# Hybrid decoder step on eight cores: one gather of forget values in place of sixteen, the last stage's splits without GpSimd, and head sums of squares on 8 rows

## The chip, the cores and the metric

The program runs on all 8 cores of one Trainium2 chip. Cores 0 to 3 are die 0, cores 4 to 7 are die 1. No core exchanges data with another; each core works on its own 520 token columns and reads all weights from memory. The metric is the device time of the slowest core, in microseconds (us).

Engines: PE is TensorE (matmul), DVE is VectorE, ACT is ScalarE, POOL is GpSimd, SP issues the weight loads.

## The reference, cut to what matters

```python
x = x + 0.5 * swiglu_ffn(x, ffn1_norm, ffn1_wg, ffn1_wu, ffn1_wd)
p = rms_norm(x, mix_norm) @ w_in              # one projection: RWKV columns | FoX q, k, v, forget | gates
# RWKV branch: the key of each head (64 channels) is normalised
kk = k * k_k
kk = kk / jnp.maximum(jnp.sqrt(jnp.sum(kk * kk, axis=-1, keepdims=True)), 1e-12)
# FoX branch: q and k of each head are RMS-normalised
k = rms_norm(k.reshape(B, T, N_HEADS_B, HEAD_DIM), fox_k_norm)
plogf = cache_logf[page_table]                # 16 pages of 128 rows, 8 heads, for each of 8 sequences
suffix = lax.cumsum(plogf, axis=1, reverse=True) - plogf
s_past = q @ past_keys * scale + Cn + suffix  # the past keys are gathered by page_table too
merged = jax.nn.sigmoid(g_a) * (y_a @ w_o_a) + jax.nn.sigmoid(g_b) * (y_b @ w_o_b)
x = x + merged @ w_out
x = x + 0.5 * swiglu_ffn(x, ffn2_norm, ffn2_wg, ffn2_wu, ffn2_wd)
```

D_MODEL is 1024, D_FF 2816, 8 heads of 64 in each branch, PAST_LEN 2048. Each core carries 512 prompt columns (of which 64 are its own to finish) and the 8 new tokens of one sampled sequence: 520 columns in all, of which 72 go through the last stage.

## The kernel before, in words

Everything is float32 in and out. A matmul of float32 values is made of three: a weight tile and its input are each split into a high part (a rounded copy) and a low part (the rest), and high*high, low*high and high*low are added in PSUM. Who makes the two parts of a weight tile is the main work of DVE and, in the last stage, of ACT and POOL.

Four stages follow one another on each core.

1. **First feed-forward**, 520 columns. Weight tiles of 512 KB (`wide_raw`) are split on DVE (L229 the high part, L231 the low part) into `wide_hi` and `wide_lo`; PE does 48 matmuls for each (L243 to L245). POOL multiplies the gate (L473), casts, and adds the result into `t_x` (L481). The stage has three parts of 8, 7 and 7 hidden blocks.
2. **Projection**, 520 columns, `w_in`. The order of the work is written out by `project_order()` as a list of steps, which PE, DVE and ACT each walk. The results go through a ring of four PSUM slots: a slot is claimed by PE, read by DVE (L913) or ACT (L1055), and freed. Between the wide tiles stand small steps. `fss` and `kss` are the head sums of squares, made by a 128x128 matrix of ones per head (`p_bsel`, in `by_halves`, L1119), so that each of the 64 rows of a head carries the same sum; then a root on ACT (L1055, L1102), a reciprocal on DVE (L958, L1019) and the multiplication (L959, L1020, L1022). `nar` are narrow tiles (L1136), `la` and `lw` the low-rank terms (also L1119), `past` the running sum of the past forget values (L978, 128 rows of 2048), `g2` is L1159. POOL, in its own list, first copies its core's columns of `t_x` (L873), then makes two index tiles (L876, L877) and issues sixteen indirect transfers for `t_past` (L881), one for each page, each to all 128 rows.
3. **Mix**: the RWKV recurrence (L1304, L1402 and others) and the attention over 2048 gathered past keys (L665) and new ones, woven by a list. `fs_s` is the table of scores; the suffix sums are in it already (`B["past"]`), and DVE adds the key products to them. Constants come in one transfer, `in_c_f`.
4. **Finish**, 72 columns: output matrices, `w_out` and the second feed-forward. It streams 98 tiles of 512 KB through 13 raw slots, 5 high slots and 4 low slots (`Stream`). PE does six matmuls of 512 columns for each (L1824 to L1826, two triples). In the last part, hidden work comes in chunks of 6 tiles, and each chunk has one L2001 and one L1977 on DVE.

Who splits what in the last stage is set by two rules:

```python
def high_by(i):
    return "dve" if i % 4 == 3 else "act"
def low_by(i):
    return "pool" if i % 4 == 1 else "dve"
```

The high part is L1812 on ACT or L1814 on DVE, the low part L1819 on DVE or POOL.

Of the kernel before, what the change touches and what calls it, by code (L numbers as in the profile page):

```python
# [69 lines left out]
PC_COLS = dict(n1=8, n2=8, n3=8, mu=14, w0=4, a0=4, kk=4, ka=4, rk=4, lnw=4, lnb=4, qn=1, kn=1, bf=1, iota=1, row8=1)  # L70
CM_COLS = dict(low=CH, lowy=CH, lev=LEVELS * CH, pairs=CH, eye=CH)
CF_COLS = dict(mask=SEQ, nsel=FT * P, nsels=P, mnew=NT)
# [256 lines left out]
class FirstFfn:  # L329
# [28 lines left out]
    def sync(self, sp):  # L358
# [7 lines left out]
        for part, n in enumerate(UP):  # L366
            ups, downs = self.stages[part]
            for j, (w, _) in enumerate(ups):
                if part or j >= 2:
                    wide.load(sp, w, DK, a["up1"][2 * self.first[part] + j])  # L370
            for j, (w, _) in enumerate(downs):
                wide.load(sp, w, n, a["down1"][part][j])
# [86 lines left out]
    def gpsimd(self, pool):  # L459
# [3 lines left out]
        for part, n in enumerate(UP):  # L463
            ups, downs = self.stages[part]
            if part:
                ring.wait(pool, self.stages[part - 1][1][-1][1])
            for j in range(n):
# [125 lines left out]
class FoxSample:  # L593
# [4 lines left out]
    def __init__(self, ctx, sems, nc, B, M, banks, pages, banks_free):  # L598
# [4 lines left out]
        self.s = B["past"]  # L603
# [54 lines left out]
    def pe_keys(self, pe, j):  # L658
        g = j // 4
        if j % 4 == 0 and g:  # L660
            pe.wait_ge(self.s_ev, g)
        keys = self.slot(pe, j)
        for f in range(FT):
            out = self.ring[g % 2][self.rows(f), j % 4 * PAGE:j % 4 * PAGE + PAGE]
            mm = self.nc.tensor.matmul(out, self.q[:, f], keys[:, f * PAGE:f * PAGE + PAGE], start=True, stop=True)  # L665
        mm.then_inc(self.kv_used, 1)

    def dve_scores(self, dve, g):
# [6 lines left out]
        else:  # L675
            s = self.s[:, 512 * (g - 1):512 * g]
            dve.wait_ge(self.kv_used, 4 * g)
            nc.vector.tensor_tensor(s, self.ring[(g - 1) % 2], s, ALU.add).then_inc(self.s_ev, 1)
# [87 lines left out]
def project_order():  # L766
# [13 lines left out]
    head += wide(FV0 + 1) + one("qss") + wide(FV0 + 2) + one("query") + wide(FV0 + 3)  # L780
# [7 lines left out]
    for f in range(FT):  # L788
        rw += one("la", f) + wide(V0 + f) + (one("key_norm", f - 1) if f else []) + one("kss", f)
    for i in range(FT):  # L790
        rw += one("nar", R0 + i, 1.7)
        if i == 0:
            rw += one("key_norm", FT - 1)
# [4 lines left out]
def project_plan(ring, wide):  # L798

    order, G, W, loads = project_order(), {}, {}, []  # L800
    for kind, n in [("wide", (w, PARTS - 1)) for w in range(2)] + order:
        if kind == "first":
            G["norm"], = ring.take(1)
        if kind not in ("wide", "nar", "fss", "qss", "lw", "la", "kss", "g2", "rk") or kind == "wide" and n[1] < PARTS - 1:
# [9 lines left out]
def project(ctx, sems, nc, ring, wide, plan, C, x, total, rs, sq, xs, before, a, o, B, store):  # L814
# [7 lines left out]
    roots = sb("roots", [P, 2, TOK])  # L822
# [6 lines left out]
    table, index8 = sb("table", [P, PAGES], I32), sb("index8", [P, PAGES], I32)  # L829
# [8 lines left out]
    v_link, p_link = sem("v_link"), sem("p_link")  # L838
    lw_mixed, tanh_done, kraw, squared, rooted = sem("lw_mixed"), sem("tanh_done"), sem("kraw"), sem("squared"), sem("rooted")
    kk_normed, k_normed, clamped = sem("kk_normed"), sem("k_normed"), sem("clamped")  # L840
# [8 lines left out]

    def sync(sp):  # L850
        sp.dma_start(table[:], a["table"]).then_inc(table_in, 16)
        sp.dma_start(bsel[:], a["bsel"]).then_inc(bsel_in, 16)
        for j, (w, src) in enumerate(plan["loads"]):
# [7 lines left out]
        sp.wait_ge(k_normed, FT)  # L861
# [8 lines left out]
    def gpsimd(pool):  # L870
# [4 lines left out]
        pool.wait_ge(table_in, 16)  # L875
        nc.gpsimd.tensor_scalar(B["index"], table[:], float(P), par("iota"), ALU.mult, ALU.add)  # L876
        link(nc.gpsimd.tensor_scalar(index8[:], table[:], float(NH), par("row8"), ALU.mult, ALU.add))  # L877
        nc.gpsimd.memset(past[:, 0:1], 0.0).then_inc(past_zeroed, 1)
# [25 lines left out]
        pool.wait_ge(past_in, 16 * PAGES)  # L904

    def vector(dve):
# [31 lines left out]
        for kind, n in order:  # L938
# [15 lines left out]
            if kind == "fss":  # L954

                dve.wait_ge(rooted, n + 1)
                k = pw[:, FK0 + n]
                link(nc.vector.reciprocal(roots[:, n % 2], roots[:, n % 2]))  # L958
                nc.vector.scalar_tensor_tensor(k, k, par("kn"), roots[:, n % 2], ALU.mult, ALU.mult).then_inc(k_normed, 1)  # L959
# [14 lines left out]
            if kind == "past":  # L974

                dve.wait_ge(past_in, 16 * PAGES)
                dve.wait_ge(past_zeroed, 1)
                link(nc.vector.tensor_tensor_scan(past[:, 0:PAST], ones(P, PAST), past[:, 0:PAST], 0.0, ALU.mult, ALU.add))  # L978
# [29 lines left out]
            if kind == "kss":  # L1008
# [3 lines left out]
                if n >= 2:  # L1012
                    dve.wait_ge(kk_normed, n - 1)
                ins = nc.vector.tensor_scalar(halves(roots[:, n % 2]), ring.wide(t), 1e-24, None, ALU.max)
                ring.read(ins, t)
            if kind == "key_norm":

                dve.wait_ge(rooted, FT + n + 1)
                link(nc.vector.reciprocal(roots[:, n % 2], roots[:, n % 2]))  # L1019
                link(nc.vector.tensor_tensor(kk[:, n], kk[:, n], roots[:, n % 2], ALU.mult))  # L1020
                dve.nop().then_inc(kk_normed, 1)
                link(nc.vector.scalar_tensor_tensor(kka[:, n], kk[:, n], -1.0, kka[:, n], ALU.mult, ALU.mult))  # L1022
            if kind == "mids":
# [1280 lines left out]
```

## Time and profile before

| | us |
|---|---|
| time, median of 3 runs | 1007.33 (1005.3 to 1009.58) |
| time of the profiled execution | 1005.15 |
| span of its slowest core (6) | 1003.2 |
| spans of die 0 (cores 0 to 3) | 979.4, 971.6, 976.7, 973.1 |
| spans of die 1 (cores 4 to 7) | 998.1, 1001.9, 1003.2, 1001.7 |
| PE busy on core 6 | 866.5 (86%) |
| DVE busy | 599.6 (60%) |
| POOL busy | 304.4 (30%) |
| ACT busy | 229.3 (23%) |
| memory read | 113.83 MB |

The profiled execution's own time is 2.0 above the span of its slowest core. Busy shares are over all four stages. On core 6 these are 0 to 408 (feed-forward), 408 to 591 (projection), 591 to 811 (mix) and 811 to 1003 (finish). On core 0 they are 0 to 408, 408 to 575, 575 to 789 and 789 to 979. PEclk is the TensorE clock granted, as a share of 2.4 GHz.

### The profile page before, as it was taken

What the parts mean: (1) busy time and instruction counts of PE and PEld (TensorE: products, weight loads), DVE (VectorE), ACT (ScalarE), POOL (GpSimd) and SP (SyncE); (2) the same over time, 40 slices, a digit from 0 to 9 for tenths busy, and PEclk for the clock granted to TensorE, in tenths of its full rate; (3) what the DMA queues carried; (4) which work ended last, traced back from release to release, by engine and by line L of the source; (5) the groups of instructions that cost most, each with busy time, mean ns of one, the idle gap of its engine ahead of it and who ended that gap; (6) DMA issues with size and microseconds to landing.
All of it is one profiled execution on the core that took longest, in us unless ns stands there. A gap on an engine that the chain in (4) does not pass through costs nothing. (4 is left out here: it accounts for less than half of the span.)

```text
span 1003.2 us, 18135 instructions; the slowest of 8 cores (971.6 to 1003.2 us)
## 1 busy us (share of the span) xinstructions
PE 866.5 (86%) x7886; PEld 764.5 (76%) x7886; DVE 599.6 (60%) x797; ACT 229.3 (23%) x342; POOL 304.4 (30%) x211
## 2 busy tenths in 40 slices
PE   2999999999999999678998647888878777879997
PEld 2999999999999999578998634776667644545554
DVE  5645445444554458267878744636455268769996
ACT  4100010000100013111212322112121154355543
POOL 5344423444235442710004320000311133324342
PEclk9999999999999999879999855868778977778888
DMA  8132232222332224223221033000321279868990
GB/s 254 64 104 87 85 105 85 93 87 74 106 105 86 91 80 137 75 73 126 85 85 54 1 85 129 7 1 2 107 65 43 65 219 344 282 194 287 306 319 21
DMA packets 34918, 115.86 MB, mean 115 GB/s; under 512 B 5768, under 2 KB 6664, under 8 KB 34840
## 3 DMA queue, kind: packets, MB, share of 16 engines
q1 hardware_dynamic: 31624, 105.24, 32.6%
q0 software_dynamic: 3072, 9.44, 3.2%
q8 instruction: 62, 1.02, 0.4%
q14 instruction: 16, 0.13, 0.0%
q10 hardware_dynamic: 144, 0.04, 0.0%
HBM read 113.83 MB, written 0.87 MB: 114 GB/s over the span
## 5 line engine op out<-in xcount | busy, mean ns | idle before, releaser
L243 PE MATMUL ring<-t_x_high,wide_hi 128*128 128x260 f32 x992 | 286.2, 289 | 40.7 <-DVE wide_lo L231 40.7
L245 PE MATMUL ring<-t_x_high,wide_lo 128*128 128x260 f32 x992 | 283.3, 286 | 0.0
L244 PE MATMUL ring<-t_x_low,wide_hi 128*128 128x260 f32 x992 | 283.0, 285 | 0.0
L243 PEld LDWEIGHTS ring<-t_x_high,wide_hi 128*128 128x128 f32 x992 | 190.5, 192 | 42.6 <-DVE wide_lo L231 23.2
L244 PEld LDWEIGHTS ring<-t_x_low,wide_hi 128*128 128x128 f32 x992 | 190.2, 192 | 0.3
L245 PEld LDWEIGHTS ring<-t_x_high,wide_lo 128*128 128x128 f32 x992 | 190.1, 192 | 0.0
L231 DVE TENSOR_TENSOR wide_lo<-wide_raw,wide_hi 128x1024 fp32r<-128x1024 f32 (+1 forms) x86 | 139.1, 1617 | 3.0
L229 DVE CAST wide_hi<-wide_raw 128x1024 fp32r<-128x1024 f32 (+1 forms) x86 | 60.3, 701 | 78.6 <-PE ring L245 56.0
L244 PE MATMUL ring<-f_hl,wide_hi 128*128 128x260 f32 x352 | 99.4, 282 | 0.0
L245 PE MATMUL ring<-f_hh,wide_lo 128*128 128x260 f32 x352 | 99.4, 282 | 0.0
L243 PE MATMUL ring<-f_hh,wide_hi 128*128 128x260 f32 x352 | 99.4, 282 | 0.0
L1819 DVE TENSOR_TENSOR stream_lo<-stream_raw,stream_hi 128x1024 fp32r<-128x1024 f32 x43 | 69.3, 1637 | 13.3 <-PE e_bank L1826 11.4
L473 POOL TENSOR_TENSOR f_gate<-f_gate,t_rs 128x520 f32<-128x520 f32 x22 | 48.5, 2206 | 82.5 <-ACT f_gate L391 82.5
L245 PEld LDWEIGHTS ring<-f_hh,wide_lo 128*128 128x128 f32 x352 | 66.3, 188 | 0.0
L243 PEld LDWEIGHTS ring<-f_hh,wide_hi 128*128 128x128 f32 x352 | 66.2, 188 | 0.0
L244 PEld LDWEIGHTS ring<-f_hl,wide_hi 128*128 128x128 f32 x352 | 66.2, 188 | 0.0
L1819 POOL TENSOR_TENSOR stream_lo<-stream_raw,stream_hi 128x1024 fp32r<-128x1024 f32 x15 | 42.0, 2797 | 71.9 <-PE e_bank L1826 39.6
L391 ACT ACTIVATE f_gate<-f_gate 128x520 f32<-128x520 f32 x22 | 14.1, 641 | 210.9 <-DVE f_gate L420 210.9
L481 POOL TENSOR_TENSOR t_x<-f_y,t_x 128x520 f32<-128x520 f32 x24 | 32.4, 1349 | 88.4 <-ACT f_y L399 88.4
L1819 DVE TENSOR_TENSOR stream_lo<-stream_raw_early,stream_hi 128x1024 fp32r<-128x1024 f32 x30 | 52.1, 1758 | 8.8 <-PE e_bank L1826 4.4
L420 DVE TENSOR_TENSOR f_up<-ring,f_gate 128x520 f32<-128x520 f32 x22 | 15.4, 700 | 67.4 <-PE ring L245 64.0
L1402 PE MATMUL m_bank<-rw_x,rw_ng 64*64 64x64 f32 (+1 forms) x672 | 32.0, 249 | 23.5 <-DVE rw_x L1389 22.8
(322 smaller groups left out, 1445.9 us busy)
## 6 DMA issues: line engine op xcount, KB each, us to landing
wide_raw<-in_up SPq DMA_DIRECT2D x44, 512.0 KB, 3.4
stream_raw<-in_up SPq DMA_DIRECT2D x28, 512.0 KB, 7.5
wide_raw<-in_w_in SPq DMA_DIRECT2D x27, 512.0 KB, 3.4
stream_raw_early<-in_up SPq DMA_DIRECT2D x16, 512.0 KB, 6.2
wide_raw<-in_down SPq DMA_DIRECT2D x16, 448.0 KB, 3.3
stream_raw<-in_down SPq DMA_DIRECT2D x13, 512.0 KB, 7.2
stream_raw_early<-in_down SPq DMA_DIRECT2D x9, 512.0 KB, 6.2
wide_raw<-in_down SPq DMA_DIRECT2D x8, 512.0 KB, 3.4
```

The lines of the kernel that those rows point to most:

```text
L229: self.nc.vector.tensor_copy(hi, raw).then_inc(self.rounded, 1)
L231: self.nc.vector.tensor_tensor(lo, raw, hi.bitcast(F32), ALU.subtract).then_inc(self.split_done, 1)
L243: self.nc.tensor.matmul(out, wh, hi[:, k, c], start=k == 0, stop=False)
L244: self.nc.tensor.matmul(out, wh, lo[:, k, c], start=False, stop=False)
L245: return self.nc.tensor.matmul(out, wl, hi[:, k, c], start=False, stop=k == kn - 1)
L391: nc.scalar.activation(buf, buf, ACT.Silu).then_inc(self.gated, 1)
L420: ring.read(self.nc.vector.tensor_tensor(halves(out), ring.wide(t), halves(by), ALU.mult), t)
L473: nc.gpsimd.tensor_tensor(gate, gate, self.rs, ALU.mult).then_inc(self.gate_ready, 1)
L481: nc.gpsimd.tensor_tensor(self.x[:, j], self.y[:, s % 2], self.x[:, j], ALU.add).then_inc(self.y_added, 1)
L1402: mm = self.nc.tensor.matmul(self.bank[u][c.rows, f * CH:f * CH + w], weights, moving, start=True, stop=True)
L1819: ops.tensor_tensor(lo, raw, hi.bitcast(F32), ALU.subtract).then_inc(self.low[who], 1)
```

## The change

Three things are changed, and a few hang on them.

**Gather.** The sixteen transfers become one: 128 rows are now 16 pages times 8 heads, each with 128 values (`rows`, from a new input `page_head`). The running sum goes over 129 columns and not 2048 (`past`), a matmul with one column (`pages`, matrix `tri`) gives what the later pages add, ACT copies it to `carry`, and DVE adds it (`carry`). The gather and its index tiles move from the start of the projection into the first feed-forward, ahead of its second part on POOL. As the sums no longer lie in the layout of the scores, PE adds them there by 16 matmuls with a selection matrix (`psels`, 512 columns more in `in_c_f`), and DVE copies where it added.

**Head sums.** A head sum goes to one row of 32 (`head_sum`, 32 output rows), all four key blocks of FoX in one PSUM slot, RWKV's in two. The root and the reciprocal are on 64 rows of 260 columns: one for FoX, two for RWKV. A second matmul (`head_spread`) spreads the result back to 128 rows in PSUM, and DVE multiplies from there. The steps are `fsum`, `ksum` (sum, root, reciprocal) and `fss`, `kss` (spread, multiply).

**Splits.** In the last stage ACT makes every high part and DVE every low part; POOL does nothing there.

```diff
-    head += one("fss", 0) + one("fss", 1) + one("fox_square", 2) + one("fox_square", 3) + wide(FF0)
-    head += one("fss", 2) + one("fss", 3)
+    head += one("fox_square", 2) + one("fox_square", 3) + wide(FF0) + one("fsum")
     for i in range(FT):
         head += one("nar", FQ0 + i)
+    for f in range(FT):
+        head += one("fss", f)
...
-        rw += one("la", f) + wide(V0 + f) + (one("key_norm", f - 1) if f else []) + one("kss", f)
+        rw += one("la", f) + wide(V0 + f)
+        if f == 2:
+            rw += one("kss", 0) + one("kss", 1)
+        if f % 2:
+            rw += one("ksum", f // 2)
...
+    def gather_past(pool):
...
+        link(nc.gpsimd.tensor_scalar(rows[:], page_head[:], float(NH), par("head"), ALU.mult, ALU.add))
+        nc.gpsimd.memset(past[:, 0:1], 0.0).then_inc(past_zeroed, 1)
+        nc.gpsimd.indirect_dma_start(past[:, 1:1 + PAGE], None, a["logf"], bass.IndirectOffsetOnAxis(rows[:, 0:1], 0))\
+            .then_inc(past_in, 16)
...
-        for j in range(PAGES):
-            at = index8[:, PAGES - 1 - j:PAGES - j]
-            nc.gpsimd.indirect_dma_start(past[:, 1 + j * PAGE:1 + j * PAGE + PAGE], None, a["logf"],
-                                         bass.IndirectOffsetOnAxis(at, 0)).then_inc(past_in, 16)
...
+            if kind in ("fsum", "ksum"):
...
+                for f in at:
+                    for half in range(2):
+                        mm = nc.tensor.matmul(ring.flat(t, HALF)[half * QROWS:half * QROWS + QROWS], head_sum(f),
+                                              squares[f][:, half * HALF:half * HALF + HALF], start=f == at[0], stop=f == at[-1])
...
+                for half in range(2):
+                    mm = nc.tensor.matmul(ring.half(t, half), head_spread(n, half), root_of[half * QROWS:half * QROWS + QROWS],
+                                          start=True, stop=True)
...
+        for m in range(4) if j % 4 == 0 else ():
+            r = slice(QROWS * g, QROWS * g + QROWS)
+            self.nc.tensor.matmul(self.ring[g % 2][:, m * PAGE:m * PAGE + PAGE], self.M["psels"][r, m * P:m * P + P],
+                                  self.past[r, 0:PAGE], start=m == 0, stop=False, skip_group_check=True)
...
-            for i in range(stream.n):
-                stream.split("pool", pool, nc.gpsimd, i)
...
+            for name, n in walk(lambda i: stream.split_low(dve, i)):
...
+            for name, n in walk(lambda i: stream.split_high(act, i)):
```

Three places show how the order of the instructions moves. The first is DVE at the head sums of FoX, before the change: `p_roots` is the root, L229 and L231 at the end are the splits of the next two wide tiles.

```order
L913 TENSOR_TENSOR t_pw<-ring,t_rs 128x520
L958 RECIPROCAL p_roots<-p_roots 128x520
L959 SCALAR_TENSOR_TENSOR t_pw<-t_pw,t_params,p_roots 128x520
L958 RECIPROCAL p_roots<-p_roots 128x520
L959 SCALAR_TENSOR_TENSOR t_pw<-t_pw,t_params,p_roots 128x520
L913 TENSOR_TENSOR t_pw<-ring,t_rs 128x520
L958 RECIPROCAL p_roots<-p_roots 128x520
L959 SCALAR_TENSOR_TENSOR t_pw<-t_pw,t_params,p_roots 128x520
L958 RECIPROCAL p_roots<-p_roots 128x520
L959 SCALAR_TENSOR_TENSOR t_pw<-t_pw,t_params,p_roots 128x520
L229 CAST wide_hi<-wide_raw 128x1024
L231 TENSOR_TENSOR wide_lo<-wide_raw,wide_hi 128x1024
```

The same place after the change (L940 is what L913 was, L988 is the one reciprocal, L985 the multiplication with the spread result in PSUM):

```order
L940 TENSOR_TENSOR t_pw<-ring,t_rs 128x520 x2
L988 RECIPROCAL p_froot<-p_froot 64x260
L229 CAST wide_hi<-wide_raw 128x1024
L231 TENSOR_TENSOR wide_lo<-wide_raw,wide_hi 128x1024
L229 CAST wide_hi<-wide_raw 128x1024
L231 TENSOR_TENSOR wide_lo<-wide_raw,wide_hi 128x1024
L985 SCALAR_TENSOR_TENSOR t_pw<-t_pw,t_params,ring 128x520 x4
```

The splits now stand right behind one short reciprocal, and the four multiplications behind the splits. The second place is PE there, after the change (L1185 sums, L1172 narrow tiles, L1193 spreads, L243 the next wide tile):

```order
L1185 MATMUL ring<-t_sq,p_heads 32x260 x4
L1185 MATMUL ring<-f_gate,p_heads 32x260 x4
L1172 MATMUL ring<-p_hn,wide_raw 128x73 x32
L1193 MATMUL ring<-p_froot,p_heads 128x260 x8
L243 MATMUL ring<-t_x_high,wide_hi 128x260
```

Before, 16 matmuls of L1119 stood there in two groups, one ahead of the wide tile FF0 and one behind it; now 8 short ones come behind it and 8 more behind the narrow tiles. The third place is POOL in the first feed-forward, after the change: L485 is the last addition of its first part, L477 the first gate of the second.

```order
L485 TENSOR_TENSOR t_x<-f_y,t_x 128x520 x8
L880 TENSOR_SCALAR t_index<-p_table,t_params 128x16
L881 TENSOR_SCALAR p_rows<-p_page_head,t_params 128x1
L882 MEMSET t_past 128x1
L883 DMA t_past<-in_logf,p_rows 128x128
L477 TENSOR_TENSOR f_gate<-f_gate,t_rs 128x520
```

These four rows stood, with x16 at the transfer, behind the copy of `t_x` at the start of the projection, ahead of everything that POOL does there.

## Rows read from the trace of the kernel before

**Rows 1.** Spans and granted clocks of the cores and dies

```profile
core 6: 1003.2 us, clock 0.884
...
die 0 (median of its cores): 974.9 us, clock 0.918
die 1 (median of its cores): 1001.8 us, clock 0.893
```

**Rows 2.** Timeline of core 6, start of the projection: DVE, PE, POOL

```profile
431.47 0.69 DVE L229 CAST wide_hi<-wide_raw 128x1024 fp32r<-128x1024 f32 x1 [22.62 <-remote]
...
433.48 0.59 PE L243 MATMUL ring<-t_x_high,wide_hi 128*128 128x260 f32 x1 [13.36 <-DVE wide_lo L231]
...
409.24 1.16 POOL L881 DMA_INDIRECT t_past<-in_logf,p_index  x1 [0.16 <-issue]
```

**Rows 3.** Core 6 there: us, busy PE PEld DVE ACT POOL, clock, DMA share, GB/s

```profile
408.00:434.00 26.00, 12.64 (x95) 12.17 (x95) 3.35 (x5) 0.69 (x1) 16.51 (x18) 0.76 0.16 49
```

**Rows 4.** The same place on core 0, PE

```profile
418.91 0.39 PE L243 MATMUL ring<-t_x_high,wide_hi 128*128 128x260 f32 x1 [0.55 <-DVE wide_lo L231]
```

**Rows 5.** Groups of core 6, 408 to 591: busy, mean ns, idle before

```profile
L958 DVE RECIPROCAL p_roots<-p_roots 128x520 f32<-128x520 f32 x4 | 13.6, 3397 | 0.9 <-ACTq L1076 0.9
...
L1119 PE MATMUL ring<-t_sq,p_bsel 128*128 128x260 f32 x32 | 9.2, 423 | 9.5 <-issue 9.5
...
L983 DVE RECIPROCAL p_nroots<-p_nroots 128x288 f32<-128x288 f32 x1 | 2.0, 1953 | 0.0
```

**Rows 6.** Timeline of PE, core 6, waits around the head sums

```profile
455.70 7.26 PE L1136 MATMUL ring<-p_hn,wide_raw 128*128 128x73 f32 x64
467.35 0.58 PE L243 MATMUL ring<-t_x_high,wide_hi 128*128 128x260 f32 x1 [4.39 <-DVE wide_lo L231]
...
557.13 2.07 PE L1119 MATMUL ring<-t_sq,p_bsel 128*128 128x260 f32 x4 [5.67 <-issue]
```

**Rows 7.** Core 6, mix: DVE's wait for constants; a group of 16 small matmuls

```profile
599.00 0.19 DVE L1278 TENSOR_TENSOR rw_cc<-t_cum,t_mid 128x32 f32<-128x32 f32 x1 [7.02 <-DMA m_fox_consts<-in_c_f]
...
L709 PE MATMUL m_bank<-m_ident,t_past 128*128 128x128 f32 x16 | 3.3, 345 | 0.2 <-DVE t_past L696 0.2
```

**Rows 8.** Groups of core 6, 811 to 1003

```profile
L1819 DVE TENSOR_TENSOR stream_lo<-stream_raw,stream_hi 128x1024 fp32r<-128x1024 f32 x43 | 69.3, 1637 | 13.3 <-PE e_bank L1826 11.4 <-ACT stream_hi L1812 1.5
...
L1812 ACT ACTIVATE stream_hi<-stream_raw 128x1024 fp32r<-128x1024 f32 x44 | 46.3, 1058 | 24.2 <-PE e_bank L1826 17.0 <-PE e_acc L1826 6.0 <-DMA stream_raw<-in_w_gate 1.0
L1819 POOL TENSOR_TENSOR stream_lo<-stream_raw,stream_hi 128x1024 fp32r<-128x1024 f32 x15 | 42.0, 2797 | 71.9 <-PE e_bank L1826 39.6 <-PE e_acc L1826 17.4 <-ACT stream_hi L1812 15.0
```

**Rows 9.** Timeline of DVE, core 6: two splits, one split, two chunk ends

```profile
943.68 4.57 DVE L1819 TENSOR_TENSOR stream_lo<-stream_raw_early,stream_hi 128x1024 fp32r<-128x1024 f32 x2
948.17 1.21 DVE L1819 TENSOR_TENSOR stream_lo<-stream_raw,stream_hi 128x1024 fp32r<-128x1024 f32 x1
949.31 0.41 DVE L2001 TENSOR_TENSOR e_hid<-e_bank,e_gate 72x256 f32<-72x256 f32 x1
...
969.45 0.41 DVE L2001 TENSOR_TENSOR e_hid<-e_bank,e_gate 72x256 f32<-72x256 f32 x1
```

**Rows 10.** Core 6, 811 to 1003: what PE waited for (total, times, longest)

```profile
PE e_bank L1824 <- DVE stream_lo L1819: 7.7, 2, 7.0
```

**Rows 11.** Timeline of PE, core 6: two matmuls of the finish, twelve apart

```profile
943.42 0.43 PE L1824 MATMUL e_bank<-stream_hi,e_hn_hi 128*72 128x512 f32 x1
...
946.57 0.43 PE L1824 MATMUL e_bank<-stream_hi,e_hn_hi 128*72 128x512 f32 x1
```

**Rows 12.** Timeline of PE, core 0: two matmuls of the finish, twelve apart

```profile
905.62 0.40 PE L1826 MATMUL e_acc<-stream_hi,e_hid_lo 128*72 128x512 f32 x1
...
908.39 0.40 PE L1826 MATMUL e_bank<-stream_hi,e_hn_lo 128*72 128x512 f32 x1
```

**Rows 13.** Core 0 by stretch, the columns of rows 3

```profile
0.00:408.00 408.00, 386.79 (x3191) 385.80 (x3192) 216.49 (x212) 53.42 (x83) 166.01 (x107) 1.00 0.33 104
900.00:920.00 20.00, 17.20 (x76) 10.08 (x75) 18.99 (x16) 9.98 (x14) 8.43 (x3) 1.00 0.94 306
```

More of the change, by code:

```diff
@@ L466, in gpsimd @@
                 ring.wait(pool, self.stages[part - 1][1][-1][1])
+            if part == 1:
+                gather(pool)
             for j in range(n):
@@ L664, in pe_keys @@
             out = self.ring[g % 2][self.rows(f), j % 4 * PAGE:j % 4 * PAGE + PAGE]
-            mm = self.nc.tensor.matmul(out, self.q[:, f], keys[:, f * PAGE:f * PAGE + PAGE], start=True, stop=True)
+            mm = self.nc.tensor.matmul(out, self.q[:, f], keys[:, f * PAGE:f * PAGE + PAGE],
+                                       start=False, stop=True, skip_group_check=True)
         mm.then_inc(self.kv_used, 1)
@@ L803, in project_plan @@
             G["norm"], = ring.take(1)
[L804 removed]
+        if kind not in ("wide", "nar", "fsum", "ksum", "fss", "qss", "pages", "lw", "la", "kss", "g2", "rk") or kind == "wide" and n[1] < PARTS - 1:
             continue
@@ L860, in sync @@
         store(sp, o["v"], pw[:, FV0:FV0 + FT, own])
-        sp.wait_ge(k_normed, FT)
+        for f in range(FT):
+            freed(sp, ("fss", f))
         store(sp, o["k"], pw[:, FK0:FK0 + FT, own])
@@ L954, in vector @@
             if kind == "fss":
[L956 to L959, printed above, removed]
+                k, t = halves(pw[:, FK0 + n]), G["fss", n]
+                ring.wait(dve, t)
+                ring.read(nc.vector.scalar_tensor_tensor(k, k, par("kn"), ring.wide(t), ALU.mult, ALU.mult), t)
+            if kind == "fsum":
+                dve.wait_ge(rooted, 1)
+                nc.vector.reciprocal(froot[:], froot[:]).then_inc(inverted, 1)
             if kind == "forget" and n == 0:
@@ L1057, in square @@
         def square(n, src):
-            if n >= 2:
-                ring.wait(act, G["fss", n - 2] if n - 2 < FT else G["kss", n - 2 - FT])
-            nc.scalar.activation(sq[:, n % 2], src, ACT.Square).then_inc(squared, 1)
+            if n >= FT:
+                ring.wait(act, G["fsum", None])
+            nc.scalar.activation(squares[n % FT], src, ACT.Square).then_inc(squared, 1)
         for kind, n in order:
@@ L1070, in scalar @@
                 square(n, pw[:, FK0 + n])
-            if kind == "fss":
-                if n >= 2:
-                    act.wait_ge(k_normed, n - 1)
-                out(("fss", n), halves(roots[:, n % 2]), ring.wide(G["fss", n]), ACT.Sqrt, scale=1.0 / DH, bias=C["eps"])
-                freed(act, ("fss", n))
+            if kind == "fsum":
+                out(("fsum", n), froot[:], ring.flat(G["fsum", n], HALF, rows=2 * QROWS), ACT.Sqrt, scale=1.0 / DH,
+                    bias=C["eps"][0:2 * QROWS])
+                freed(act, ("fsum", n))
                 act.nop().then_inc(rooted, 1)
@@ L1085, in scalar @@
                 nc.scalar.activation(nsq[:], pn[:, FQ0:FQ0 + FT, 1:NARX], ACT.Square).then_inc(q_squared, 1)
+            if kind == "pages":
+                out(("pages", n), carry[:], ring.flat(G["pages", n], 1))
+                freed(act, ("pages", n))
+                act.nop().then_inc(carried, 1)
             if kind == "qss":
@@ L1780, in take @@
         return list(range(self.n - n, self.n))
[L1782 to L1792 removed]
     def wait_low(self, eng, i):
[L1795 to L1796 removed]
+        eng.wait_ge(self.low, i + 1)
     def load(self, sp, i, src):
@@ L2197, in constants @@
     ident, bsel = f(s == t), f(s // DH == t // DH)
+    row = np.arange(QROWS)[None, :]
+    heads = np.concatenate([f(row == 2 * i + s // DH) for i in range(FT)]
+                           + [f((s % QROWS == 2 * i + t // DH) & (s < 2 * QROWS)) for i in range(FT)], 1)
     r, q = s % CH, np.arange(CH)[None, :]
```

162 lines of the change are left out of this document (86 added, 76 removed).

## The prediction, before the changed kernel was run

> **What bounds the kernel now.** I read four views, in this order: the spans of the cores, the timeline where the stages meet, the groups of each stage, and the timeline of the last stage.
>
> The spans [rows 1] show two groups of cores. Die 0 takes 974.9 us, die 1 1001.8, and core 6 ends last at 1003.2. The first feed-forward takes 408 us on both dies, with PE busy 386.8 of it at clock 1.00 [rows 13]: PE bounds it, and nothing in the change touches PE there.
>
> The dies part at the start of the projection. There PE of core 6 stands still for 13.36 us, waiting for DVE's low part, and DVE itself stood 22.62 us for something that the trace calls remote [rows 2]. At the same place PE of core 0 waits 0.55 [rows 4]. What runs meanwhile on POOL are the sixteen gathers; the first stands at 409.24 [rows 2], and POOL is busy 16.51 of the 26 us in which core 6 moves 49 GB/s [rows 3]. The other cores of die 1 show the same kind of wait. So this stall is the first item.
>
> In the projection PE waits in two sorts of places [rows 6]. At 467.35 it waits 4.39 for a low part, since DVE had three reciprocals of 3.40 us among its work ahead of the splits. Before the head sums of RWKV (L1119) it waits 9.5 in all [rows 5], 5.67 at once [rows 6]: the square or the free PSUM slot is late, behind reciprocals again.
>
> In the finish the chunk of six tiles is the unit. Two chunks of core 6 take 969.45 - 949.31 = 20.14, so 10.07 each [rows 9]. On core 0, where the clock is 1.00, DVE is busy 18.99 of 20 us and PE 17.20 [rows 13]: DVE bounds it. On core 6 PE is as full as DVE: twelve matmuls take 946.57 - 943.42 = 3.15, 0.2625 each [rows 11], against 2.77 or 0.231 on core 0 [rows 12].
>
> **The gather.** Removed: fifteen transfers, and all of them from the start of the projection. Core 6 is rid of the 13.36 wait and DVE takes up its splits as on core 0. The one transfer left stands in the first feed-forward, where POOL is busy 166 of 408 us [rows 13]; its index work and one issue of 1.16 [rows 2] go into that idle time. Queued behind it on POOL are the gate multiplications of the second part, so if the transfer's table loads were late, PE would wait there; they are loaded behind the first part's tiles, with the DMA share at 0.33 [rows 13], so I take 0. If one gather stalls the loads as a sixteenth of what sixteen do, it costs 0.8. Term: -13.4; the bounds are -13.4 and 0 (the stall has another cause).
>
> **The head sums.** DVE loses eight reciprocals of 3.40 [rows 5], four at L958 and four as long at L1019, 27.2 us. It gains three of 260 columns. From 520 columns in 3.397 and 288 in 1.953 [rows 5] a column costs 6.2 ns, so 260 take 1.78, three 5.3. DVE is 21.9 lighter, and the running sum over the past shrinks from 2048 to 129 columns besides. PE trades 32 matmuls of L1119, 9.2 us [rows 5], for 16 sums and 16 spreads of the same length: the same 9.2, or about half if the two halves run side by side in different rows of the array. What counts is PE's waits: 4.39 goes, since the splits now stand behind one short reciprocal; the 9.5 before the RWKV sums goes, since the sums are asked for after a later tile. Together -13.9. The new chain (sum, root, reciprocal, spread) has the 32 narrow matmuls over it, which take half of 7.26 or more (the record joins two sets) [rows 6]; reciprocal and root are 1.78 and some 1.6, about even. For waits that come back there and at the last narrow tiles I put +2. Term: -12, with bounds -10 (some cover gone) and -17 (halves side by side).
>
> The Trainium skill (TensorEngine Tiling (Array Packing), Key Properties) says that different tiles of the array can load and multiply in parallel. By that the -17 end would be the right one. No row here has these forms.
>
> **The mix.** Added are 16 matmuls of 128 columns ahead of the keys. The nearest row is a group of 16, 3.3 us [rows 7]; at half clock twice that. Some fall into PE's waits. And the constants grow from 1160 to 1672 columns, 262 KB; DVE waits 7.02 for them already [rows 7], so at 300 GB/s [rows 13] 0.9 more is on the path. Term: +5, bounds +2 and +8.
>
> **The finish.** Each low part on DVE takes 1.21 when POOL is idle; two beside a POOL split took 4.57, 2.28 each [rows 9]; the mean is 1.637 [rows 8]. POOL's own take 2.80 [rows 8]. With POOL out I take 1.21. A chunk then costs DVE 6 x 1.21 + 0.7 = 8.0, ACT 6 x 1.06 = 6.3 [rows 8] and its other work, about 7, and PE at full clock 36 x 0.231 + 0.4 = 8.7. PE bounds it: (10.07 - 8.7) x 11 chunks = -15. The transfers are the next floor: with all 13 slots full at the start 53 tiles of 0.524 MB remain, at 306/0.94 = 326 GB/s [rows 13] 85 us, and 8 for the last tile's way out: 93, against 11 x 8.7 = 96. It just does not bind; at 300 GB/s it would give 101, or -10. The stretch before the chunks has one wait of 7.0 for a low part [rows 10]; shorter splits take some of it: -3, bounds 0 and -5.
>
> **Sum.** -13.4 - 12 + 5 - 3 - 15 = -38.4. Against the profiled execution's own 1005.15 that is 966.8; the median of the runs stands 2.2 above, so 969.
>
> **Rivals.**
>
> *The low clock becomes the bound.* Core 6, whose mean granted clock is 0.884 [rows 1], takes 0.2625 per matmul; its PE needs 36 x 0.2625 + 0.4 = 9.85 per chunk, already nearly the 10.07. If that core keeps it, the chunks give only 0.2 x 11 = -2.5 and the sum is -26: 981. For it: rows 11. Against it: core 0 holds 1.00 in the same stretch [rows 13], and held it through the feed-forward, where PE is fuller. The Trainium skill (TensorE: Matmul & The Clock Gate, Part 1) says that a peak-current limiter holds a die at 13/16 of the clock once three of its cores run dense matmuls. By that rule every core would be at 0.81 in the finish; rows 11 agree, rows 13 do not.
>
> *The stall stays*, as it is not the gathers that hold the loads but the other die's copy of something else: -25 and 982. Against it: it begins and ends with them.
>
> *Both*: -12.5, 995.
>
> *Slower.* The short split of 1.21 might not be POOL's absence but where the tile lies or how the DMA writes it. If every low part cost 2.28, a chunk would cost 6 x 2.28 + 0.7 = 14.4 and eleven would add 47; with -13.4, -12 and +5 that is +27, or 1034. The finish is slower from 1.56 per split on ((10.07 - 0.7) / 6). The kernel is slower when the eleven chunks lose the 20.4 of the other terms, 1.85 each, so from 1.87 per split on. Rows 9 speak against it: 1.21 and 2.28 stand side by side in the same chunk.
>
> *It doesn't do what it says*: the projection's waits move to PSUM slots, as the ring has only four and each spread holds one until DVE multiplies, and the loads bound the chunks. Then nothing but the stall is won, less the mix: -8 and 999.
>
> **How the numbers follow.** Forecast 0.50; low clock 0.25; stall stays 0.12; both 0.05; little left 0.04; slower 0.04. The likeliest case by itself reaches from 959 (bounds -17, +2, -5, with the chunks at -15) to 982 (-10, +8, 0, -10); both ends together are unlikely. The range runs from 955, for the spread of the runs, to 988, to take in the low clock and the stall. A measurement of this kernel can tell about 0.5%, 5 us, from no change. Faster by more than that 0.94, within it 0.02, slower 0.04.
>
> **What would show it.** In the changed profile: no remote wait of DVE around 420, and dies nearer by 13 us; DVE's reciprocals in the projection of 1.8 and no PE wait of 4.39; the rest of the projection 145 us long from 421 on core 6, where it was 157 from 434; low parts of 1.2 throughout the finish; chunks of 8.7 at clock 1.00, or of 9.85 at 0.81. The mix longer by 5. I am wrong if the low parts stay above 1.56, if the chunks stay at 10 with DVE idle (then the loads bound them), or if PE waits for PSUM slots at the spreads.

## The result, and the profile after

The changed kernel takes 954.4 us (median of 4 runs, 948.37 to 958.86), the one before 1006.32 in the same job: a ratio of 0.948, 95% interval 0.9399 to 0.956. Forecast was 969, with a range from 955 to 988, so the time lies just below the range. The gain is 52 us where the sum said 38.4. The slowest cores of the two profiled executions differ by 46.1 (1003.2 and 957.1), as the mix of core 7 took 231.5 us. An experiment is given without an interval where nearly all executions of the kernel before beside it had one die over 1% longer than the other, and is then read by its stretches.

The spans and clocks after, to be read against [rows 1]:

```profile
core 7: 957.1 us, clock 0.918
...
die 0 (median of its cores): 937.7 us, clock 0.925
die 1 (median of its cores): 945.9 us, clock 0.923
```

The dies stood 26.9 us apart and now stand 8.2 apart. To see where the time went I measured four stretches on every core, by the first and last matmul of each on the timeline: the projection (first tile to the last head product), the mix (to the first streamed tile), the first part of the finish, and the chunks. Means over the four cores of a die, in us, from one profiled execution of each kernel:

```
                    projection     mix            first part     chunks
                    die 0  die 1   die 0  die 1   die 0  die 1   die 0  die 1
before              170.5  184.1   210.4  223.2   74.7   74.4    110.7  111.3
after               148.0  148.8   213.6  224.5   69.7   69.8     95.4   95.5
forecast (die 1)           -25.4          +5             -3             -15
measured (die 1)           -35.3          +1.3           -4.6           -15.8
```

Of the -35.3, 13.6 is the difference between the dies before, the stall. So the head sums gave about -21.7 where -12 was forecast, and the mix cost 3 to 4 less than forecast. These two make most of the miss.

**The start of the projection.** The stall of [rows 2] is gone. This is core 7's GpSimd in the first feed-forward, where the gather now stands (start, length, engine, line, operation, and the idle time ahead in brackets):

```profile
162.16 1.31 POOL L485 TENSOR_TENSOR t_x<-f_y,t_x 128x520 f32<-128x520 f32 x1 [4.44 <-ACT f_y L401]
163.46 1.23 POOL L880 TENSOR_SCALAR t_index<-p_table,t_params 128x16 int32<-128x16 int32 x1
164.78 0.27 POOL L881 TENSOR_SCALAR p_rows<-p_page_head,t_params 128x1 int32<-128x1 int32 x1
...
165.37 1.17 POOL L883 DMA_INDIRECT t_past<-in_logf,p_rows  x1 [0.17 <-issue]
168.69 2.26 POOL L477 TENSOR_TENSOR f_gate<-f_gate,t_rs 128x520 f32<-128x520 f32 x1 [2.14 <-ACT f_gate L393]
```

After the gather GpSimd still idles 2.14 us until ScalarE has the gate: the gather costs nothing there. And at the place of [rows 2, 4], PE of core 7 resumes as core 0 did:

```profile
421.79 0.39 PE L243 MATMUL ring<-t_x_high,wide_hi 128*128 128x260 f32 x1 [0.56 <-DVE wide_lo L231]
```

**The projection.** Core 0 never had the stall, so it shows the head sums alone. The waits of its PE, before and then after (total, times, longest):

```profile
PE ring L1119 <- issue: 6.7, 3, 3.2
PE ring L243 <- DVE wide_lo L231: 4.9, 2, 4.4
PE ring L1159 <- ACT t_pn L1105: 3.7, 1, 3.7
PE ring L1136 <- issue: 1.5, 1, 1.5
PE ring L1152 <- ACT p_nsq L1085: 1.3, 1, 1.3
```

```profile
PE ring L1213 <- ACT t_pn L1141: 3.7, 1, 3.7
PE ring L1206 <- ACT p_nsq L1117: 1.2, 1, 1.2
PE ring L243 <- DVE wide_lo L231: 0.6, 1, 0.6
```

12.6 us of waiting are gone: 6.7, 4.4 and 1.5. But the stretch is 21.6 shorter (169.6 to 148.0). The rest is in the clock that TensorE was granted. The rows are core 0 by stretch, the columns of [rows 3], before and after:

```profile
419.00:575.00 156.00, 137.39 (x988) 132.14 (x988) 122.38 (x185) 39.09 (x58) 31.82 (x38) 0.89 0.23 70
```

```profile
421.00:555.00 134.00, 128.47 (x1022) 121.95 (x1022) 94.35 (x179) 30.59 (x50) 25.21 (x30) 0.98 0.23 78
```

PE is busy 8.9 us less, with no less to compute, and the granted clock went from 0.89 to 0.98. Before, the work right behind such a wait took about twice its time. TensorE had stood 2.94 us here:

```profile
541.49 2.07 PE L1119 MATMUL ring<-t_sq,p_bsel 128*128 128x260 f32 x4 [2.94 <-issue]
543.36 1.94 PE L1119 MATMUL ring<-t_pw,p_lora 128*128 128x260 f32 x4
544.73 0.79 PE L243 MATMUL ring<-t_x_high,wide_hi 128*128 128x260 f32 x1
```

The same four low-rank matmuls take 1.14 after, with no wait ahead of them:

```profile
528.39 1.15 PE L1193 MATMUL ring<-p_kroot,p_heads 32*128 32x260 f32 x8
529.47 1.14 PE L1155 MATMUL ring<-t_pw,p_lora 128*128 128x260 f32 x4
```

The granted clock of the two places (the column behind POOL) is 0.50, which is 1.2 GHz, before, and 1.00, which is 2.4 GHz, after:

```profile
541.50:546.50 5.00, 5.00 (x15) 4.23 (x16) 4.93 (x4) 1.20 (x1) 3.33 (x6) 0.50 0.02 3
```

```profile
528.00:533.00 5.00, 5.00 (x38) 4.35 (x38) 4.83 (x7) 2.33 (x3) 4.75 (x4) 1.00 0.02 3
```

**The reciprocals and the head products**, groups of core 0:

```profile
L1055 DVE RECIPROCAL p_kroot<-p_kroot 64x260 f32<-64x260 f32 x2 | 3.5, 1770 | 1.0 <-ACT p_kroot L1138 1.0
L1193 PE MATMUL ring<-p_kroot,p_heads 32*128 32x260 f32 x16 | 2.3, 404 | 0.0
L1185 PE MATMUL ring<-t_sq,p_heads 128*32 128x260 f32 x16 | 2.1, 388 | 0.0
...
L988 DVE RECIPROCAL p_froot<-p_froot 64x260 f32<-64x260 f32 x1 | 1.8, 1770 | 1.7 <-ACTq L1108 1.7
```

The 1.78 read off two rows in the prediction is 1.77. The four groups of sums and spreads together take 8.5 us for 64 records. Each of these float32 matmuls leaves two records in the trace. Before, 16 matmuls left the 32 records of L1119. At the head sums of FoX it was 8 matmuls with 16 records, and the 16 matmuls named for that place in the section on the change are these records. Now there are 32 matmuls and 64 records, so the matmuls doubled. The prediction set 32 records against 32 matmuls and took them for the same work. Where the clock was full, four records of L1119 took 1.04, or 0.26 each, and 32 would take 8.3. Now eight records pass in 1.15, or 0.14 each, while each still lasts about 0.4: two halves run in the time of one. The Trainium skill (TensorEngine Tiling (Array Packing), Key Properties) says that different tiles can load and multiply in parallel; the trace agrees with these two figures. Running side by side thus pays back the doubled number, and saves nothing beyond that.

**The finish**, core 7's low parts and core 0's chunks:

```profile
L1855 DVE TENSOR_TENSOR stream_lo<-stream_raw,stream_hi 128x1024 fp32r<-128x1024 f32 x58 | 68.0, 1220 | 12.1 <-ACT stream_hi L1848 8.7 <-PE e_bank L1863 3.5
...
L1848 ACT ACTIVATE stream_hi<-stream_raw 128x1024 fp32r<-128x1024 f32 x58 | 58.3, 1052 | 6.6 <-PE e_bank L1863 6.3 <-ACT e_root L2047 0.2
```

```profile
860.95 0.42 DVE L2033 TENSOR_TENSOR e_hid<-e_bank,e_gate 72x256 f32<-72x256 f32 x1
...
928.61 0.42 DVE L2033 TENSOR_TENSOR e_hid<-e_bank,e_gate 72x256 f32<-72x256 f32 x1 [0.44 <-ACT e_gate L2073]
```

Every low part takes 1.220 where the mean was 1.637 [rows 8]. Eight chunks take 928.61 - 860.95 = 67.66, 8.46 each; 8.7 was forecast. PE now bounds it:

```profile
870.00:890.00 20.00, 20.00 (x92) 12.29 (x90) 17.68 (x20) 16.03 (x20) 0.00 (x0) 1.00 1.00 339
```

PE is busy 20.00 of 20 us, against 17.20 in [rows 13]; the DMA share is 1.00 at 339 GB/s. Six tiles of 0.524 MB in 8.46 us are 372 GB/s, so PE uses more than arrives, and lives in part on the slots that were filled ahead. All eight cores have chunks of 8.45 or 8.46: the low clock of core 6 [rows 11] did not come back in this execution. They also show 0.94 to 1.00 from 845 to 935, where core 6 had 0.81 before:

```profile
890.00:990.00 100.00, 96.33 (x378) 59.20 (x377) 90.52 (x79) 52.61 (x67) 41.38 (x15) 0.81 0.81 261
```

### The profile page after: what moved, and what is told of

Read it like the earlier page. It is cut to its first block and busy times, and to the rows that moved or that the text cites. A ratio compares the mean times of both kernels' runs of the same rounds, so it can differ in the third digit from the quotient of the medians.

```text
span 957.1 us, 18233 instructions; the slowest of 8 cores (928.4 to 957.1 us)
## 1 busy us (share of the span) xinstructions
PE 851.1 (89%) x7952; PEld 751.1 (78%) x7952; DVE 548.1 (57%) x792; ACT 241.0 (25%) x358; POOL 223.3 (23%) x171
## 3 DMA queue, kind: packets, MB, share of 16 engines
q0 software_dynamic: 2592, 8.46, 3.0%
## 5 line engine op out<-in xcount | busy, mean ns | idle before, releaser
L243 PE MATMUL ring<-t_x_high,wide_hi 128*128 128x260 f32 x992 | 284.2, 286 | 24.3 <-DVE wide_lo L231 24.3
L243 PEld LDWEIGHTS ring<-t_x_high,wide_hi 128*128 128x128 f32 x992 | 188.7, 190 | 26.3 <-issue 20.3
L231 DVE TENSOR_TENSOR wide_lo<-wide_raw,wide_hi 128x1024 fp32r<-128x1024 f32 (+1 forms) x86 | 138.1, 1605 | 3.0
L243 PE MATMUL ring<-f_hh,wide_hi 128*128 128x260 f32 x352 | 99.4, 282 | 0.0
L229 DVE CAST wide_hi<-wide_raw 128x1024 fp32r<-128x1024 f32 (+1 forms) x86 | 60.3, 701 | 66.3 <-PE ring L245 66.3
L477 POOL TENSOR_TENSOR f_gate<-f_gate,t_rs 128x520 f32<-128x520 f32 x22 | 48.6, 2209 | 78.6 <-ACT f_gate L393 78.6
L243 PEld LDWEIGHTS ring<-f_hh,wide_hi 128*128 128x128 f32 x352 | 66.2, 188 | 0.0
L1848 ACT ACTIVATE stream_hi<-stream_raw 128x1024 fp32r<-128x1024 f32 x58 | 58.3, 1052 | 6.6 <-PE e_bank L1863 6.3
L485 POOL TENSOR_TENSOR t_x<-f_y,t_x 128x520 f32<-128x520 f32 x24 | 32.3, 1344 | 88.5 <-ACT f_y L401 88.5
L1456 PEld LDWEIGHTS m_bank<-rw_x,rw_ng 64*64 64x64 f32 (+1 forms) x672 | 28.2, 158 | 30.5 <-issue 28.4
```

Of the source, the lines that this page charges most:

```text
L229: self.nc.vector.tensor_copy(hi, raw).then_inc(self.rounded, 1)
L231: self.nc.vector.tensor_tensor(lo, raw, hi.bitcast(F32), ALU.subtract).then_inc(self.split_done, 1)
L243: self.nc.tensor.matmul(out, wh, hi[:, k, c], start=k == 0, stop=False)
L477: nc.gpsimd.tensor_tensor(gate, gate, self.rs, ALU.mult).then_inc(self.gate_ready, 1)
L1456: mm = self.nc.tensor.matmul(self.bank[u][c.rows, f * CH:f * CH + w], weights, moving, start=True, stop=True)
L1848: self.nc.scalar.activation(self.hi[:, i % HIGH_DEPTH], self.slots[i % STREAM_DEPTH], ACT.Copy).then_inc(self.high, 1)
```

## The experiments

There are ten kernels. They ran in three jobs, each on a chip of its own, and the kernel before ran beside them at 1011.5 (first four), 1005.7 (next four) and 1007.4 (last two). The stretches are means over cores, as above. The die that has the stall is not always die 1: in the first and the last of these jobs it was die 0. It is called the stalled die below, also where a kernel has no stall.

**moved.** The kernel before, with all sixteen gathers in the first feed-forward:

```diff
             if part:
                 ring.wait(pool, self.stages[part - 1][1][-1][1])
+            if part == 1:
+                gather(pool)
```

> The kernel before, with its sixteen gathers moved into the first feed-forward, ahead of its second part on GpSimd; nothing else. If it is the place that costs (the gathers compete with the loads that open the projection), the 13.4 us wait of die 1 disappears there, dies 0 and 1 are nearly equal to the end of the projection, and the time is 992 to 995. Sixteen gathers take 20 us on GpSimd where 5.3 are free, so a wait of up to 15 us may come at the second part; if that happens on both dies, the time is 1005 or more and the number of gathers counts, not only the place. If the stall has another cause, the wait stays at the start of the projection and the time is 1006.

Measured: 1009.9 (1004.84 to 1012.26), no gain. The projection takes 169.7 on every core, on both dies: the stall there is gone. But it starts at 417.3 in place of 403.6, on both dies. On core 5 (die 1) GpSimd gets to the gates of the second part late, VectorE waits 16.87 for its gate, and TensorE for VectorE:

```profile
184.12 0.95 POOL L866 DMA_INDIRECT t_past<-in_logf,p_index  x1 [0.27 <-issue]
185.10 1.29 POOL L477 TENSOR_TENSOR f_gate<-f_gate,t_rs 128x520 f32<-128x520 f32 x1
186.47 0.70 DVE L422 TENSOR_TENSOR f_up<-ring,f_gate 128x520 f32<-128x520 f32 x1 [16.87 <-POOL f_gate L477]
189.38 0.58 PE L243 MATMUL ring<-t_x_high,wide_hi 128*128 128x260 f32 x1 [10.89 <-DVE wide_lo L231]
```

PE waits 10.89 there. On die 0 the disturbance of one die has moved along as well: from 164 to 186 the matmuls of its cores come late 3 to 7 times with no releaser in the trace, those of die 1 never. On core 3, one of them:

```profile
181.16 0.38 PE L245 MATMUL ring<-t_x_high,wide_lo 128*128 128x260 f32 x1 [2.54 <-issue]
```

So the gathers cause the stall: moving sixteen only moves the loss to where their 20 us of issue have no cover either. That the number counts is shown by the next run.

**one_late.** The changed kernel, with its one gather back at the start of the projection:

```diff
-            if part == 1:
-                gather(pool)
...
         nc.gpsimd.tensor_copy(B["x_own"], x[:, :, own]).then_inc(x_own_in, 1)
+        gather_past(pool)
```

> The changed kernel, with its one gather back at the start of the projection. If the number of gathers makes the stall, it costs a sixteenth, 1 us or less, and the time stays at 954. If any software transfer there holds the loads of die 1, the wait of 13 us is back on cores 4 to 7 only and the time is about 967.

Measured: 951.11 (948.2 to 952.53), projection 148.3 on the stalled die and 148.0 on the other. The place is worth nothing that shows once there is one gather.

**heads_split.** The changed kernel without the gather part; the sixteen gathers stand where they stood.

```diff
+        for j in range(PAGES):
+            at = index8[:, PAGES - 1 - j:PAGES - j]
+            nc.gpsimd.indirect_dma_start(past[:, 1 + j * PAGE:1 + j * PAGE + PAGE], None, a["logf"],
+                                         bass.IndirectOffsetOnAxis(at, 0)).then_inc(past_in, 16)
```

> The changed kernel without its gather part: the sixteen gathers, the sum over 2048 columns and the scores as before; head sums and splits as changed. The stall of 13.4 us is back on die 1, the 16 selection matmuls are gone. If the stall is the price of the gathers and the mix gained nothing, the time is 954 + 13.4 - 3 = 964 to 967. The projection of die 0, from the first projection matmul to its last head product, then takes 148 us as in the changed kernel if the head sums alone made it shorter, or about 152 if the shorter running sum (4.4 us of VectorE) had a part in it.

Measured: 964.95 (959.86 to 987.83). The projection takes 148.7 on the other die, where the changed kernel has 148.0, and 162.3 on the stalled one. So the stall costs 13.6 again, and the 21.8 between 170.5 and 148.7 are the head sums; the long running sum over 2048 columns costs 0.7 at most. A mix without the selection matmuls took 210.5 on the other die and 221.0 on the stalled one (means of before, moved, heads_split and split), with them 212.4 and 223.0 (after, one_late, long_recips, pool_low and pool_dummy): +1.9 and +2.0, where +5 was forecast. Single cores differ by more than that, and so do the kernels' means: on the other die they run from 209.5 to 212.0 without and from 211.2 to 213.6 with the matmuls. That the mix got longer by about 2 rests on the means over 16 and 20 cores alone; that it is less than 5 is clear.

**split.** The kernel before, with only the splits changed:

```diff
-            for i in range(stream.n):
-                stream.split("pool", pool, nc.gpsimd, i)
...
-            for name, n in walk(lambda i: stream.split("dve", dve, nc.vector, i)):
+            for name, n in walk(lambda i: stream.split_low(dve, i)):
```

> The kernel before with only the last stage's splits changed: ScalarE makes every high part, VectorE every low part, GpSimd none. Low parts of 1.22 us, chunks of 8.45 us as in the changed kernel against 10.15, the stretch before the chunks 4 us shorter: 1006 - 19 - 4 = 983 to 986. The rival, that the chunks got short because the cores reached the last stage earlier or at another clock, gives chunks near 10 and 1005.

Measured: 986.65 (984.14 to 990.83); chunks of 8.46, 95.3 for all of them, first part 69.9. The term stands by itself and does not need the others.

**long_recips.** The changed kernel with VectorE's time put back on a spare tile:

```diff
                 dve.wait_ge(rooted, 1)
+                for _ in range(3):
+                    link(nc.vector.reciprocal(scr[:], scr[:]))
...
                 dve.wait_ge(rooted, n + 2)
+                for _ in range(2):
+                    link(nc.vector.reciprocal(scr[:], scr[:]))
```

> The changed kernel with seven reciprocals of 128x520 (3.40 us each) on a spare tile added on VectorE where the old ones stood: three ahead of the FoX reciprocal, two ahead of each RWKV one. VectorE's work in the projection is then about that of before (22 us more), the head sums stay on 8 rows. Theory A: the projection got 21.9 us shorter because VectorE's shorter queue took away TensorE's waits and, with each wait, a stretch at half clock behind it; then waits of 3 to 5 us come back, the matmuls behind them take twice their time again, and the projection takes 160 to 168 us where it took 148. Theory B: it got shorter because the head sums run side by side on TensorE; then it stays within 148 to 152.

Measured: 982.31 (981.54 to 985.87), ratio to the kernel before 0.9753 (0.9699 to 0.9807), and the projection 178.5, 30 longer than 148. Theory A holds, and by more than its range. The waits of PE on core 0:

```profile
PE ring L1199 <- DVE p_kroot L1061: 11.5, 2, 5.9
PE ring L1199 <- DVE p_froot L992: 5.4, 1, 5.4
```

```profile
542.51 2.10 PE L1199 MATMUL ring<-p_kroot,p_heads 32*128 32x260 f32 x8 [5.57 <-DVE p_kroot L1061]
544.54 2.10 PE L1161 MATMUL ring<-t_pw,p_lora 128*128 128x260 f32 x4
```

The new waits are 17 us on core 0, and its projection is 29.6 longer (177.6 against 148.0). The remaining 12.7 are the matmuls behind the waits: the same eight spreads take 2.10 where they took 1.15, the low-rank product 2.10 where it took 1.14. One reason for the excess over the range: here the reciprocals stand on the chain between sum and spread, where the old ones stood beside a wide tile. For the same reason the run shows what waits of this kind cost, but does not part the shorter reciprocals from the new order of the steps: how much of the -21.7 each of the two gave is open.

**pool_low.** ScalarE makes all high parts, GpSimd again every fourth low part:

```diff
+    def low_by(i):
+        return "pool" if i % 4 == 1 else "dve"
```

> The changed kernel with GpSimd making every fourth low part again; ScalarE still makes all high parts. If GpSimd's share beside VectorE is what lengthened the low parts, they rise to 2.2 and more beside it, but VectorE has only 4.5 of 6 to make: chunks between 8.45 and 10, with waits of TensorE for a low part, time 958 to 972. If the gain came from ScalarE taking all high parts instead, the chunks stay at 8.45 and the time at 954.

Measured: 962.97 (962.32 to 965.38), ratio 0.9562 (0.9509 to 0.9615), chunks of 9.32 to 9.49 for 8.46, and the first part 74.3. Of the 1.7 us per chunk, taking the high parts from VectorE gives about 0.8 and taking GpSimd out then gives the other 0.9.

**pool_dummy.** GpSimd does 25 subtractions that nobody needs:

```diff
+            for k in range(25):
+                pool.wait_ge(p_spare, k + 1)
+                pool.wait_ge(stream.used, 4 * k + 1)
+                nc.gpsimd.tensor_tensor(spare[:], spare[:], spare[:], ALU.subtract).then_inc(p_spare, 1)
```

> The changed kernel with GpSimd doing 25 subtractions of 128x1024 on a spare tile during the last stage, one for every four tiles, needed by nobody. If a two-operand operation on GpSimd slows the VectorE operation that stands beside it, some low parts rise from 1.22 to over 2 us, one in four to two in four, a chunk then costs VectorE about 8.0 + 1.5 to 3 us, and chunks grow towards 9 to 10; the time is 955 to 970. If the old low parts were long for another reason, nothing moves: 1.22, 8.45, 954.

Measured: 967.82 (964.58 to 969.68), ratio 0.9618 (0.9563 to 0.9673), chunks of 9.43. VectorE has the same work as in the changed kernel, and core 7's group reads

```profile
L1855 DVE TENSOR_TENSOR stream_lo<-stream_raw,stream_hi 128x1024 fp32r<-128x1024 f32 x54 | 84.5, 1611 | 4.6 <-PE e_bank L1863 2.4 <-ACT stream_hi L1848 2.2
```

with a mean of 1.61 for 1.22. A two-operand operation on GpSimd slows the one beside it on VectorE whatever it is for. The Trainium skill (SBUF — State Buffer, Who interferes with whom) says that VectorE and GpSimd share a port pair as an exclusive lock, and that a VectorE instruction with two inputs in SBUF contends for it with a GpSimd instruction that reads SBUF. The trace agrees: of the 98 low parts of core 7, 22 take 1.75 to 2.92 us, all of them beside an operation of GpSimd, and every other one takes 1.21 to 1.23. Not each one that overlaps is slowed: 34 that do are among the short ones.

**keep_lg.** This run takes on three waits that the changed kernel has left. Of its changes, two loads and the new order of the steps are shown:

```diff
-            sp.dma_start(bsel[:], a["bsel"]).then_inc(sel_in, 16)
-            sp.dma_start(ident[:], a["ident"]).then_inc(sel_in, 16)
...
+            rw += one("kss", 2) + one("kss", 3) + one("nar", LG0, 1.7)
+        if i == 2:
+            rw += one("lg_mix")
```

> The changed kernel with three small moves. The identity and the matrix of ones stay in memory from the projection on, so the finish does not load them again (TensorE waits 7.4 us there for e_ident). In the mix only the attention steps wait for the large constants (VectorE waits 8.1 us for them). The narrow tile of the gate is made before the last two, and its sigmoid ahead of the last mixing (TensorE waits 3.7 us for it). If all three waits end last where they stand: 15 us less, 940. If what is waited for next (the streamed tiles in the finish, the Gram matrices in the mix) is only a little behind, 4 to 8 less: 946 to 950.

Measured: 943.35 (941.66 to 943.72, and one of 958.96), ratio 0.9369 (0.9301 to 0.9437), the fastest with all its work in it, and between its two forecasts. The projection takes 146.2 for 148.4, the mix 214.6 for 219.0; the finish is unchanged. The projection and the mix are means over all eight cores. The wait for the constants moved from VectorE to PE (core 7):

```profile
PE m_bank L1363 <- DMA m_fox_consts<-in_c_f: 7.8, 1, 7.8
```

The two intervals, against 0.948 (0.9399 to 0.956) for the changed kernel, overlap, but the shares of the stretches agree with a gain of 6 to 7 us, and the medians show 11.

**keep_all.** The recurrence's constants are kept too, and PE waits for the attention's at their first reader:

```diff
-            sp.dma_start(consts[:], a["c_m"]).then_inc(consts_in, 16)
+        sp.dma_start(B["keep_cm"], a["c_m"]).then_inc(B["keep_in"], 16)
```

> As the run before (matrices kept, gate tile earlier), with the recurrence's constants (c_m) kept in memory from the projection too, and TensorE waiting for the attention's constants only at the first step that reads them. In the run before, TensorE waited 7.8 us at the first turn of the mix and VectorE 3.3. If nothing else stands behind this wait, 5 to 7 us less: 936 to 939. If the wait for the attention's constants comes back at the first scores, which stand 4 us later, 0 to 3 us less: 940 to 943.

Measured: 945.63 (944.27 to 946.33), above both forecasts. The mix shrank again, to 210.5 in the mean and 203.2 on the other die, but the time did not follow: the stalled die's mix is 217.9, and the slowest core sets the time.

**few_gathers.** This run looks at what makes the mix of one die longer. It leaves out 26 of the 32 gathers of past keys and values, so its output is not the reference's:

```diff
+            pool.nop().then_inc(self.kv_left, 1)
+            return
```

> The changed kernel with 26 of the 32 gathers of past keys and values left out (the attention then uses six pages over and over, so its output is not the reference's). In every run one die's mix is 10 to 13 us longer than the other's, the same die that showed the stall at the sixteen gathers. If the software transfers hold VectorE and ScalarE there too, both dies now take the 210 us of the faster one or less. If it is another cause, the clock or the shape of the streams, the dies still stand 10 us apart.

Measured: 939.35 in one run. The mix is 209.5 on die 0 and 212.6 on die 1, 3 us apart where all other kernels have 8 to 15, and it is die 0, the stalled one of this job, that is now the shorter. So in this one execution most of what sets the dies apart in the mix goes with the 26 gathers. Whether it is their issue that holds the engines, or the data that they bring, was not measured.

## Why the prediction was right or wrong

**What bounds the kernel, and the stall: right.** The wait of 13.36 was the gathers' and is gone; the stretches of before and heads_split put it at 13.6. That one wait of core 6 came so near to the mean of the die is in part luck: on core 5 the longest such wait was 5.3, and its projection was as long (185.6 and 183.7). How the gathers hold one die stays open. That one gather is free in the feed-forward held too. The rival "the stall stays" fell.

**The head sums: the step that failed.** It said "What counts is PE's waits: 4.39 goes [...] the 9.5 before the RWKV sums goes", put +2 for waits that come back, and got -12. The waits went as said, 12.6 on core 0, and only small ones came back. What the term put at nothing, without a reason, is the stretch behind a wait: the matmuls there run at the lower level of the clock, 1.2 GHz, for some microseconds (2.07 for 1.04, and 7.22 for 6.10 of a wide tile). That was 9 us on core 0. The term was -21.7 on die 1. The rows for it stood in the trace of before: a granted clock of 0.89 over the projection of core 0, and in [rows 6] four records of L1119 that take 2.07 right behind a wait of 5.67. A second step was wrong and did no harm: the matmuls of the head sums doubled, and that two halves run side by side pays this back. It was to give the -17 end, and gave nothing; -21.7 lies beyond that end for another reason.

**The mix: sign right, size too large.** +5 was made of 3.3 to 6.6 for the matmuls and 0.9 for the constants. The matmuls keep PE busy for 5.5 on core 6. The wait for the longer constants is 5.3 to 8.1 on the cores of die 1, where it was 6.8 to 8.7, so the 0.9 does not show. On the path 1.3 to 2.0 arrive. That the rest falls into PE's waits, the cover that the prediction named and did not count, is likely but not shown.

**The finish: right.** -4.6 and -15.8 for -3 and -15. Low parts of 1.22 as read off [rows 9]; pool_dummy shows the mechanism. The low clock, the main rival at 0.25, did not show in any profiled execution with GpSimd idle, 8.45 to 8.54 per chunk (means of eight) on all cores. Whether it comes in others is open: in the run of heads_split that took 987.83, two cores had a mean clock of 0.874, and no trace tells in which stage. The Trainium skill (TensorE: Matmul & The Clock Gate, Part 1) says that a peak-current limiter holds a whole die at 13/16 of the clock once three of its cores run dense matmuls. The traces after do not agree, and of die 1 before only half does: cores 6 and 7 had 0.81 from 890 to 990, cores 4 and 5 had 1.00:

```profile
890.00:990.00 100.00, 86.89 (x381) 51.41 (x379) 95.67 (x82) 51.16 (x66) 39.31 (x16) 1.00 0.76 252
```

This row is core 4's. Its chunks took 10.15 in the mean and those of core 6 10.07, so before the change the low clock cost nothing there.

**The slower side** (short splits for another reason) fell with pool_dummy and split.

Terms by size on die 1: -13.6, -21.7, +1.3, -4.6, -15.8, in sum -54.4 in the means of die 1, against -52 by the medians.

## What to carry to other kernels

Price a wait of TensorE with the slow stretch behind it: look at the granted clock and at the matmuls' mean right after the wait, not only at the idle column. The clock column of a short window right behind the wait tells it best. Before moving work to an idle GpSimd, look at what VectorE does at that moment, since the help can cost the helped engine more than it takes off. And when a transfer's issue is to be hidden, compare its total issue time with the free stretch: one of 1.2 us fits where sixteen fit in neither of the two places tried.

## What the runs showed of the hardware

- While sixteen indirect transfers are issued in a row (20 us) at the start of the projection, VectorE of one die's cores stands for 19 to 24 us and the projection of that die takes 13.6 longer; the other die is left alone. It was die 1 in the trace of before and die 0 in those of heads_split and split. The mix of one die is 8 to 15 us longer than the other's, and 3 with 26 of its 32 gathers left out.
- Right behind waits of TensorE of 2.94 us (before) and 5.57 us (long_recips), the granted clock was 0.50 and the matmuls took twice their time; 12.6 us of waits cost 21.6 in all on core 0, and 17 added ones cost 29.6.
- A reciprocal costs 6.2 ns per column. Rows did not matter: 64 rows of 260 take 1.77, and 128 rows take 1.95 for 288 columns and 3.40 for 520.
- A subtraction of 128x1024 on VectorE takes 1.22 alone and up to 2.92 beside one of GpSimd.
- Core 0 took 339 GB/s for 20 us, with the DMA share at 1.00, while the other seven streamed too and PE was busy all of it.
